# Memory keys and values inside heads 2 and 3 of the attention, the w_glu unit in head 5

## The chip, the cores and the metric

The kernel runs on 8 cores of one Trainium2 chip, all with the same program. Its time is the device time of the slowest core, in microseconds; the median over runs is compared.

## The reference

One layer of a hybrid decoder for a prompt of 4096 tokens and one new token for each of eight sequences, all in fp32:

```python
xn = rmsnorm(x, g_norm); z = xn @ w_in            # 1024 wide, cut into:
q, k, v, f, gate_a, u, gate_s, q_m, gate_m = split(z)
fox = softmax(q k / 8 + c_q - c_k, causal) v      # 6 heads of 64; c: sums of log_sigmoid(f + b_f)
ssm = s5_scan(u)                                  # 24 groups, complex state
m = rmsnorm(mem_prompt, g_mem)                    # 256 memory tokens
mem_k, mem_v = split(m @ w_mem_kv)                # outputs too
mem = softmax(q_m mem_k / 8) mem_v                # 4 heads of 64
s = gelu(ssm); s = s * sigmoid(s @ w_glu + b_glu)
y = rmsnorm(x + concat(fox * silu(gate_a), s * silu(gate_s), mem * silu(gate_m)) @ w_out, g_final)
```

The new token does the same against a paged cache of 1024 past tokens and a cache of memory keys and values. Each core owns every eighth prompt token (512) and one new token, and makes the keys, values and scan states of all tokens itself.

## The kernel before

It has four stages, each written as one program for each engine. In the first (`project`, up to some 618 us) x is multiplied by w_in in blocks of 512 tokens, each product split into high and low halves, with the S5 scan beside it. The second is the attention (`fox`), which runs in the same engine programs behind the projection. The third, `memory_and_new_token`, starts behind a barrier of all engines at some 827 us and holds the w_glu unit, the memory keys and values, the memory attention and the new token's attention. The fourth, `mix_out`, multiplies by w_out from some 919 us.

**The attention.** `fox.tensor` goes through 6 heads `h` of 32 key tiles `kb` (128 keys). For each tile TensorE makes scores for the core's queries (L1763 to 1765) into one of three score banks of PSUM, banks 0 to 2, ScalarE makes the exponentials (L1695, `probs`), which VectorE and GpSimd add up. The tiles are taken in runs of four: four tiles of scores, then the sums over the values of the run before (L1780, in banks 6 or 7). Later tiles have fewer queries, so the widths fall from 512 columns to 16. Between the scores stands the first pass of the next head (`first_pass`, L1730 and 1732, in banks 3 and 4), which gives the row maxima to VectorE. Bank 5 is used briefly in each head: for turning the maxima (`turn_maxima`, L1741) at tile 28, and for the fold of the head before behind the second run (`fold`, L1797), from which VectorE's `finish` normalises and gates the head's result. The scores of tile n + 3 go into the bank of tile n, so they wait for its exponential.

All instructions of an engine run in the order in which the program issues them. SyncE loads, in one queue, head h + 2's keys and values during head h (`load_keys`, a half of the keys when half and all of head h's scores are made), then stores head h's result (`store`, L1501, when it is gated). The parts of a loop turn that wait for head h's end run while head h + 1 is computed. GpSimd gathers the pages of the past (`past.gather`) in heads 2 to 5, two in each, at tiles 11 and 27.

**The block behind it.** SyncE loads the memory tokens, w_mem_kv, the new token's rows, then w_out. TensorE makes the unit (`mx.unit`, L1912 and 1916), turns the memory tokens that VectorE has normalised (L2233), multiplies them by w_mem_kv (L2239), turns the keys (L2246) and begins the memory attention's scores (L2256). VectorE, in order, does `later_pages`, squares, turned tokens, `scores_and_maxima` of the new token (L2027 to 2040), `mx.gated_unit` (L1937 to 1941), the copies of keys and values (L2172, 2174), and a loop over four query tiles into which the new token's further steps are woven: `below_maxima` (L2046) stands at the end of the first turn and waits for GpSimd's reduction of the maxima over all partitions (L2147). ScalarE splits w_out's high halves (L1945), GpSimd the low ones (L1949).

Of the kernel before, what the change touches and what calls it, by code (L numbers as in the profile page):

```python
# [55 lines left out]
XR = 4  # L56
# [587 lines left out]
def project(nc, c, a, o, s5, gates, y_own, ys, fx):  # L644
# [36 lines left out]
    with ExitStack() as s:  # L681
# [447 lines left out]
        def _(act):  # L1129
# [63 lines left out]
            for b in range(NB):  # L1193
                for n in range(first[b], first[b + 1]):
# [160 lines left out]
def fox(nc, c, a, o, past, mx, at_front, at_s5, at_drive, at_x):  # L1355
# [16 lines left out]
    PRE_IN = 28  # L1372
    busy = range(2 * RUN + 1, 2 * RUN + 3)
# [55 lines left out]
    def cuts(h):  # L1429
        return late_cut if h == 0 else pre_cut  # L1430

# [54 lines left out]
    def sync(sp):  # L1486
# [36 lines left out]
        sp.wait_ge(mx.p_in, 32)  # L1523

# [56 lines left out]
    def gpsimd(pool):  # L1581
        def add_head(h):
            for kb in POOL_TILES:
# [11 lines left out]
                if 2 <= h < 2 + NPG // 2 and kb % (NT // 2) == NT // 2 - 5:  # L1595
                    past.gather(pool, a, 2 * (h - 2) + kb // (NT // 2))
# [35 lines left out]
    def vector(dve):  # L1632
# [16 lines left out]
        def finish(h):  # L1649
            dve.wait_ge(folded, h + 1)  # L1650
            dve.reciprocal(rec[:], c.bank[5][:, HQ:2 * HQ]).then_inc(o_rec, 1)
# [3 lines left out]
            dve.tensor_tensor(on[:], c.bank[5][:, 0:HQ], rec[:], M_).then_inc(o_norm, 1)  # L1655
# [25 lines left out]
    def scalar(act):  # L1681
        act.activation(c.warm[:], c.minus_half[:, 0:1], ACT.Exp)
        for h in range(NF):
            for kb in range(NT):
# [10 lines left out]
                act.activation(p[:, n % PS, q0:], score_bank(n)[:, q0:OWN], ACT.Exp, bias=c.negc[:, h, kb:kb + 1]).then_inc(ex, 1)  # L1695
                if h and kb == RUN:
# [11 lines left out]
        mx.gelus(act)  # L1708

    fx.scalar = scalar  # L1710
# [25 lines left out]
    def turn_maxima(pe, h):  # L1736
        pe.wait_ge(nm_done, QT * (h + 1))
        if h >= 2:
            pe.wait_ge(o_norm, h - 1)
        for r in range(QT):  # L1740
# [6 lines left out]
    def tensor(pe):  # L1747
# [35 lines left out]
        def fold(h):  # L1783
# [9 lines left out]
            for r in range(2):  # L1793
                rows, half = slice(HD * r, HD * (r + 1)), slice(HQ * r, HQ * (r + 1))
                for w, x, t0, start, stop in ((halves[:], osb[:], 0, True, True), (ones, acc[:, h % 2], HQ, True, False),
                                              (ones, acc_pool[:, h % 2], HQ, False, True)):
                    mm = pe.matmul(c.bank[5][rows, t0:t0 + HQ], w, x[:, half], start=start, stop=stop, skip_group_check=True)  # L1797
# [58 lines left out]

class OutWeights:
# [4 lines left out]
    def __init__(self, nc, sb, y_own, ys, par):  # L1862
# [7 lines left out]

        self.fox_og = sb("fox_og", [P, 2, OWN // 2])
        self.fox_stored = [nc.alloc_semaphore(f"fox_stored{j}") for j in range(2)]

    def place(self, nc, s):

        def sb(name, shape, dt=F32):
            return s.enter_context(nc.sbuf_tensor(name, shape, dt))

        NKS = self.NKS
# [3 lines left out]
        self.sig = sb("mx_sig", [P, NKS, OWN])  # L1883
        self.sgs = sb("mx_sgs", [P, NKS])
        self.am = sb("mx_am", [P, 5, OWN])
        self.gf, self.xs = sb("g_fin", [P, D]), sb("mx_xs", [1, D])
        (self.m_in, self.xs_in, self.w_in, self.w_hi, self.w_split, self.glu_done, self.sig_done, self.s_done,
         self.s_glu, self.s_sig, self.s_step) = (nc.alloc_semaphore("mx_" + n) for n in (
             "m_in", "xs_in", "w_in", "w_hi", "w_split", "glu", "sig", "s", "s_glu", "s_sig", "s_step"))
# [15 lines left out]
    def unit(self, pe, c):  # L1905
# [3 lines left out]
        pe.wait_ge(self.gelu, 2)  # L1909
        for e in range(NKS):  # L1910
            for k in range(NKS):
                mm = pe.matmul(c.bank[e][:], self.wg[:, k, e * P:(e + 1) * P], self.y_own[:, k], start=(k == 0), stop=(k == NKS - 1))  # L1912
            mm.then_inc(self.glu_done, 1)
        for e in range(NKS):
            for k in range(NKS):
                mm = pe.matmul(c.bank[3][:, e:e + 1], self.wg[:, k, e * P:(e + 1) * P], self.ys[:, k:k + 1], start=(k == 0), stop=(k == NKS - 1),
                               skip_group_check=True)
        mm.then_inc(self.s_glu, 1)
# [6 lines left out]
    def unit_gates(self, act, c):  # L1925
        act.wait_ge(self.p_in, 32)
# [630 lines left out]
```

## Time and profile before

| | us |
|---|---|
| median of 3 runs | 1001.06 (996.73 to 1003.75) |
| the profiled execution | 990.67 |
| its span, slowest core (core 5) | 988.8 |
| spans of the eight cores | 969.1 to 988.8 |
| TensorE busy in it | 902.6 (91%) |

The times of rows are those of the profiled execution on its slowest core, counted from the first instruction. A name such as "banks<-y_own,w_glu" says what an instruction writes and reads; "x18" says that a row stands for 18 instructions that follow each other; the bracket is the idle time of the engine just before it and what ended it.

### The profile page before, as it was taken

The numbers are of one execution on the slowest core, as the hardware profiler recorded it, in microseconds if no ns is written. First come the engines' busy times: TensorE is split into PE (matmuls) and PEld (weight loads), VectorE is DVE, ScalarE is ACT, GpSimd is POOL, SyncE is SP. The second block draws the span as 40 slices with busy tenths as digits, with TensorE's granted clock in tenths as the row PEclk, the third lists the DMA queues.
The fourth block names the chain that finished last, engine by engine and source line by source line (L and its number), as shares of the span: only waits on it lengthen the run. The fifth ranks groups of instructions, "written<-read, shape, count | busy, mean of one in ns | idle before, by whom it ended". The sixth has DMA issues, their size and how long they took to land. (4 is left out here: it accounts for less than half of the span.)

```text
span 988.8 us, 14385 instructions; the slowest of 8 cores (969.1 to 988.8 us)
## 1 busy us (share of the span) xinstructions
PE 902.6 (91%) x5446; PEld 693.1 (70%) x5446; DVE 585.9 (59%) x961; ACT 305.7 (31%) x612; POOL 143.2 (14%) x214
## 2 busy tenths in 40 slices
PE   6989999999998999999988979999999996856897
PEld 6869888798887988888766757666566663335684
DVE  6555275573745647367787735677778853775323
ACT  6442251412314123142242210444444353041200
POOL 1136400000000000000001000221233340033000
PEclk9998999999999999999989989999999997755787
DMA  8435143351432724438174876598589315820211
GB/s 228 171 99 130 55 138 80 99 139 67 129 77 88 140 70 132 70 113 180 33 182 142 84 196 158 116 211 178 127 197 204 87 33 157 253 67 1 64 43 64
DMA packets 113613, 118.75 MB, mean 120 GB/s; under 512 B 66814, under 2 KB 82792, under 8 KB 112010
## 3 DMA queue, kind: packets, MB, share of 16 engines
q1 hardware_dynamic: 109498, 110.38, 45.3%
q10 hardware_dynamic: 2736, 4.29, 1.6%
q0 software_dynamic: 1312, 3.18, 1.4%
q8 instruction: 43, 0.70, 0.3%
q14 instruction: 24, 0.20, 0.1%
HBM read 84.00 MB, written 33.81 MB: 119 GB/s over the span
## 5 line engine op out<-in xcount | busy, mean ns | idle before, releaser
L1275 PE MATMUL banks<-x_hi,w_hi 128*128 128x512 f32 x488 | 196.9, 403 | 7.1 <-DVE x_lo L914 4.7
L1275 PE MATMUL banks<-x_lo,w_hi 128*128 128x512 f32 x488 | 194.4, 398 | 0.0
L1275 PE MATMUL banks<-x_hi,w_lo 128*128 128x512 f32 x488 | 194.2, 398 | 0.0
L1275 PE MATMUL banks<-w_hi,x_hi 128*128 128x390 f32 x256 | 97.5, 381 | 24.3 <-DVE x_lo L914 22.3
L1695 ACT ACTIVATE probs<-banks,negc 128x512 f32<-128x512 f32 (+7 forms) x192 | 86.4, 480 | 100.2 <-PE banks L1765 91.2
L1275 PEld LDWEIGHTS banks<-x_hi,w_hi 128*128 128x128 f32 x488 | 93.0, 191 | 30.8 <-issue 6.3
L1275 PEld LDWEIGHTS banks<-x_hi,w_lo 128*128 128x128 f32 x488 | 92.9, 190 | 22.1
L1275 PEld LDWEIGHTS banks<-x_lo,w_hi 128*128 128x128 f32 x488 | 92.9, 190 | 20.7 <-issue 0.2
L1617 DVE TENSOR_REDUCE part_max<-banks 128x1 f32<-128x512 f32 x120 | 79.9, 685 | 34.0 <-PE banks L1732 16.8
L1275 PE MATMUL banks<-w_hi,x_lo 128*128 128x390 f32 x256 | 90.9, 355 | 0.0
L1275 PE MATMUL banks<-w_lo,x_hi 128*128 128x390 f32 x256 | 90.9, 355 | 0.0
L990 DVE TENSOR_TENSOR u_stage<-banks,rstd_rows 128x512 f32<-128x512 f32 x24 | 28.1, 1172 | 79.3 <-PE banks L1275 78.1
L942 POOL TENSOR_TENSOR rstd<-mean_sq,minus_half 128x4 f32<-128x4 f32 x9 | 9.7, 1081 | 450.2 <-DVE mean_sq L970 450.2
L1275 PEld LDWEIGHTS banks<-w_hi,x_hi 128*128 128x128 f32 x256 | 51.0, 199 | 34.0 <-DVE x_lo L914 20.4
L1763 PE MATMUL banks<-qhi,k_hi_lo 128*128 128x512 f32 (+7 forms) x192 | 71.4, 373 | 0.0
L1647 DVE TENSOR_TENSOR prob_sums<-prob_sums,probs 128x480 f32<-128x480 f32 (+21 forms) x132 | 60.3, 457 | 11.0 <-ACT probs L1695 5.8
L1730 PE MATMUL banks<-k_one,qone 66*128 66x512 f32 x120 | 57.1, 492 | 10.4 <-DMA k_one<-khi_t 5.9
L914 DVE SCALAR_TENSOR_TENSOR x_lo<-x_raw,par,x_hi 128x512 fp32r<-128x512 f32 x72 | 50.7, 749 | 25.6 <-ACT x_hi L909 25.6
L1764 PE MATMUL banks<-qlo,k_one 66*128 66x512 f32 (+7 forms) x192 | 58.9, 307 | 0.0
L1780 PE MATMUL banks<-probs,v_tok 128*64 128x512 f32 (+29 forms) x384 | 57.6, 406 | 0.0
L909 ACT ACTIVATE x_hi<-x_raw,par 128x512 fp32r<-128x512 f32 x72 | 48.0, 716 | 30.5 <-DMA x_raw<-in_x_t 30.4
L1275 PEld LDWEIGHTS banks<-w_hi,x_lo 128*128 128x128 f32 x256 | 51.1, 200 | 2.0 <-issue 1.7
(372 smaller groups left out, 1422.6 us busy)
## 6 DMA issues: line engine op xcount, KB each, us to landing
x_raw<-in_x_t SPq DMA_DIRECT2D x72, 256.0 KB, 5.2
w_lo_raw<-in_w_in SPq DMA_DIRECT2D x4, 1536.0 KB, 9.8
out_v_all<-v_stage SPq DMA_DIRECT2D x32, 192.0 KB, 3.5
u_ft<-u_stage SPq DMA_DIRECT2D x24, 256.0 KB, 2.0
u_chunks<-u_ft SPq DMA_DIRECT2D x64, 96.0 KB, 4.1
k_one<-khi_t SPq DMA_DIRECT2D x24, 256.0 KB, 5.5
k_hi_lo<-khi_t SPq DMA_DIRECT2D x12, 512.0 KB, 12.5
k_hi_lo<-klo_t SPq DMA_DIRECT2D x12, 512.0 KB, 14.7
```

Source lines behind the costliest of these rows:

```text
L909: act.activation(xhi[:, n % NSLOT], xin[:, n % XR], ACT.Copy, scale=gn[:, k:k + 1]).then_inc(hi_done, 1)
L914: dve.scalar_tensor_tensor(xlo[:, n % NSLOT], xin[:, n % XR], gn[:, k:k + 1], xhi[:, n % NSLOT].bitcast(F32), M_, S_).then_inc(lo_done, 1)
L942: pool.tensor_tensor(rstd[:, b % 2], rin[:], c.minus_half[:, 0:TB // P], ALU.pow).then_inc(rstd_done, 1)
L990: dve.tensor_tensor(ust[:], bank[:].rearrange("p (n t) -> p t n", t=STEP), rbc[:].rearrange("p (n t) -> p t n", t=STEP), M_).then_inc(dve_ ...
L1275: mm = pe.matmul(dst, lhsT, rhs, start=(k == 0 and ws is whi and xs is xhi), stop=(k == KD - 1 and ws is wlo))
L1617: dve.tensor_reduce(pm[:, h % 2, r, ch:ch + 1], pre_bank(h, n)[:], AX.X, ALU.max).then_inc(pre_max, 1)
L1647: dve.tensor_tensor(acc[:, h % 2, q0:], acc[:, h % 2, q0:], p[:, n % PS, q0:], A_).then_inc(added, 1)
L1695: act.activation(p[:, n % PS, q0:], score_bank(n)[:, q0:OWN], ACT.Exp, bias=c.negc[:, h, kb:kb + 1]).then_inc(ex, 1)
L1730: mm = pe.matmul(bank[:], q_of(h)[2][:, r * P:(r + 1) * P], kones[h % 2][ch // 2][:, TB * (ch % 2):TB * (ch % 2 + 1)], start=True, stop=True)
L1763: pe.matmul(bank[:, q0:OWN], ksts[j][:, keys], qhi[:, q0:], start=True, stop=False)
L1764: pe.matmul(bank[:, q0:OWN], kones[j][P * kb // QD][:, P * kb % QD:P * kb % QD + P], qlo[:, q0:], start=False, stop=True)
L1780: pe.matmul(c.bank[6 + h % 2][HD * half:HD * (half + 1), q0:OWN], vs[h % 2][:, kb, :], p[:, n % PS, q0:], start=(kb < 2), stop=(kb >= NT - ...
```

## The change

The memory keys and values are made inside the attention. A class `Memory` loads the memory tokens and w_mem_kv in head 0's turn of SyncE's loop, squares the tokens during head 1 (ScalarE, at tiles 20, 22, 24 and 26), turns them in bank 5 during head 2 (TensorE, with ScalarE copying them back), and multiplies them by w_mem_kv in heads 2 and 3. Row scales are put on with the copies out of PSUM. The results are stored in head 3's turn, the new token's rows and the memory caches loaded in head 4's. The unit is made in head 5, in banks 3 to 6; its GELU goes behind the last block of the projection and its sigmoids behind the attention. The last head's fold takes bank 0. The gathers of pages move to heads 4 and 5, four in each. The block behind the attention begins with the load of w_out, the new token's products and the memory attention's scores. Names in SBUF are placed anew; `mix_out` computes as before.

```diff
                     take(n)
+                    if b == NTB and i == 11:
+                        act.wait_ge(s5.y_out, 3 * NTB)
+                        act.wait_ge(s5.s_out, 2)
+                        fx.gelus(act)
...
+    def fold_bank(h):
+        return c.bank[5 if h + 1 < NF else 0]
...
+            if h == 0:
+                mem.load(sp, a)
+            if h == 3:
+                mem.store(sp, o)
+            if h == 4:
+                sp.wait_ge(sc, NT * (h + 1))
+                mem.load_new(nc, sp, a, o)
             store(h)
...
-                if 2 <= h < 2 + NPG // 2 and kb % (NT // 2) == NT // 2 - 5:
-                    past.gather(pool, a, 2 * (h - 2) + kb // (NT // 2))
+                if h == mem.TURN_HEAD and kb == POOL_TILES[0]:
+                    mem.scale(pool)
+                if h == mem.LAST_HEAD + 1 and kb == POOL_TILES[0]:
+                    pool.wait_ge(mem.copies, mem.KEYS_AT)
+                if h > mem.LAST_HEAD and kb in POOL_TILES[0::2]:
+                    past.gather(pool, a, NPG // 2 * (h - mem.LAST_HEAD - 1) + POOL_TILES.index(kb) // 2)
...
+                if h == mem.SQ_HEAD and kb in mem.SQ_TILES:
+                    mem.square(act, mem.SQ_TILES.index(kb))
+                if h == mem.TURN_HEAD and kb in mem.COPY_TILES:
+                    mem.copy_turned(act, mem.COPY_TILES.index(kb))
+                if h == mem.TURN_HEAD and kb == mem.FIRST_COPY:
+                    mem.take(act, 0)
+                if h == mem.LAST_HEAD and kb == mem.SECOND_COPY:
+                    mem.take(act, 1)
+                if h == mem.LAST_HEAD and kb == mem.KEYS_COPY:
+                    mem.take_keys(act)
...
-        mx.gelus(act)
-
-    fx.scalar = scalar
+        mx.unit_gates(act, c, mem.sig)
+
+    fx.scalar, fx.gelus = scalar, mx.gelus
...
+                    if h == mem.TURN_HEAD and kb in mem.TURN_TILES:
+                        if kb == mem.TURN_TILES[0]:
+                            pe.wait_ge(o_norm, h)
+                        mem.turn(pe, mem.TURN_TILES.index(kb))
+                    if h == mem.TURN_HEAD and kb in mem.FIRST_TILES:
+                        i = mem.FIRST_TILES.index(kb)
+                        mem.project(pe, 0, 2 * i, 2 * i + 2)
+                    if h == mem.LAST_HEAD and kb in mem.SECOND_TILES:
+                        i = mem.SECOND_TILES.index(kb)
+                        if i == 0:
+                            pe.wait_ge(o_norm, h)
+                        mem.project(pe, 1, 2 * i, 2 * i + 2)
+                    if h == mem.LAST_HEAD and kb == mem.KEYS_TILE:
+                        mem.turn_keys(pe)
+                    if h == NF - 1 and kb in UNIT_TILES:
+                        i = UNIT_TILES.index(kb)
+                        if i == mx.NKS - 1:
+                            pe.wait_ge(o_norm, h)
+                        mx.unit(pe, c, i)
+                    if h == NF - 1 and kb == UNIT_TILES[-1] + 1:
+                        mx.new_unit(pe, c)
...
+    SQUARES, TURNS = 4, KD // 2
+    SQ_HEAD, TURN_HEAD, LAST_HEAD = 1, 2, 3
+    SQ_TILES = (20, 22, 24, 26)
+    TURN_TILES, COPY_TILES = (13, 15, 17, 19), (14, 16, 18, 20)
+    FIRST_TILES, FIRST_COPY = range(21, 25), 26
+    SECOND_TILES, SECOND_COPY, KEYS_TILE, KEYS_COPY = range(13, 17), 19, 21, 23
+    XT_AT, KV_AT, KEYS_AT = SQUARES + KD, SQUARES + KD + MT, SQUARES + KD + MT + 1
+    NEW_IN = 16 * 12
...
+    def load(self, sp, a):
+        sp.dma_start(self.x[:], a["mem_prompt"].rearrange("o (t p) d -> p (o t) d", p=P)).then_inc(self.in_, 16)
+        sp.dma_start(self.w[:], a["w_mem_kv"].rearrange("o (k p) n -> p (o k) n", p=P)).then_inc(self.in_, 16)
...
+    def square(self, act, n):
+
+        t, half = divmod(n, 2)
+        act.wait_ge(self.in_, 32)
+        act.activation(self.kv[:, n % 2], self.x[:, t, D // 2 * half:D // 2 * (half + 1)], ACT.Square,
+                       accum_out=self.square_sums[:, n:n + 1]).then_inc(self.copies, 1)
+
...
+    def turn(self, pe, j):
+
+        if j:
+            pe.wait_ge(self.copies, self.SQUARES + 2 * j)
+        else:
+            pe.wait_ge(self.in_, 32)
+        for i in range(2):
+            for t in range(self.MT):
+                k = 2 * j + i
+                tr = pe.transpose(self.c.bank[5][:, (2 * i + t) * P:(2 * i + t + 1) * P], self.x[:, t, k * P:(k + 1) * P], self.c.ident[:])
+        tr.then_inc(self.products, 1)
+
+    def copy_turned(self, act, j):
+
+        act.wait_ge(self.products, j + 1)
+        for i in range(2):
+            k = 2 * j + i
+            act.activation(self.x[:, :, k * P:(k + 1) * P], self.c.bank[5][:, 2 * i * P:2 * (i + 1) * P].rearrange("p (t q) -> p t q", q=P),
+                           ACT.Copy, scale=self.gm[:, k:k + 1]).then_inc(self.copies, 1)
+
+    def project(self, pe, t, k0, k1):
+        if k0 == 0:
+            pe.wait_ge(self.copies, self.XT_AT)
+        for k in range(k0, k1):
+            mm = pe.matmul(self.c.bank[5][:], self.x[:, t, k * P:(k + 1) * P], self.w[:, k, :], start=(k == 0), stop=(k == KD - 1))
+        if k1 == KD:
+            mm.then_inc(self.products, 1)
+
+    def take(self, act, t):
+        act.wait_ge(self.products, self.TURNS + t + 1)
+        act.wait_ge(self.scaled, 3)
+        act.activation(self.kv[:, t, :], self.c.bank[5][:], ACT.Copy, scale=self.rstd[:, t:t + 1]).then_inc(self.copies, 1)
+
+    def turn_keys(self, pe):
+        pe.wait_ge(self.copies, self.KV_AT)
+        for b in range(2):
+            for t in range(self.MT):
+                tr = pe.transpose(self.c.bank[5][:, b * NMEM + t * P:b * NMEM + (t + 1) * P], self.kv[:, t, b * P:(b + 1) * P], self.c.ident[:])
+        tr.then_inc(self.products, 1)
+
+    def take_keys(self, act):
+        act.wait_ge(self.products, self.TURNS + self.MT + 1)
+        act.activation(self.kt[:].rearrange("p a n -> p (a n)"), self.c.bank[5][:], ACT.Copy).then_inc(self.copies, 1)
...
-            pool.wait_ge(step, MT + 1)
-            pool.tensor_tensor(rstd[:], rin[:], c.minus_half[:, 0:MT], ALU.pow).then_inc(powed, 1)
             pool.wait_ge(at, MAX_AT)
             pool.partition_all_reduce(mxa[:], rmax[:], P, bass.bass_isa.ReduceOp.max).then_inc(pool_, 1)
...
             later_pages(dve)
-            dve.wait_ge(x_in, 16)
-            for t in range(MT):
-                dve.tensor_tensor_reduce(junk[:], x[:, t, :], x[:, t, :], 1.0, 0.0, M_, A_, ss[:, t:t + 1]).then_inc(step, 1)
-                dve.wait_ge(step, t + 1)
-            dve.tensor_scalar(rin[:], ss[:], 1.0 / D, EPS, M_, A_).then_inc(step, 1)
-            dve.wait_ge(powed, 1)
-            for t in range(MT):
-                dve.tensor_scalar(x[:, t, :], x[:, t, :], rstd[:, t:t + 1], None, M_).then_inc(step, 1)
-            dve.wait_ge(loaded, 16)
-            for k in range(KD):
-                dve.wait_ge(pe1, k + 1)
-                dve.tensor_scalar(xt[:, k, :], c.bank[4 + k % 4][:, 0:NMEM], gm[:, k:k + 1], None, M_).then_inc(step, 1)
-            for t in range(MT):
-                if t == 0:
-                    scores_and_maxima(dve)
-                    mx.gated_unit(dve)
-                dve.wait_ge(pe1, KD + t + 1)
-                dve.tensor_copy(kv[:, t, :], c.bank[4 + t][:]).then_inc(step, 1)
-            dve.wait_ge(pe1, KD + MT + 1)
-            dve.tensor_copy(kt[:].rearrange("p a n -> p (a n)"), c.bank[0][:]).then_inc(step, 1)
+            scores_and_maxima(dve)
+            mx.gated_unit(dve)
...
-            mx.unit(pe, c)
-            pe.wait_ge(step, 2 * MT + 1)
-            for k in range(KD):
-                if k >= 4:
-                    pe.wait_ge(step, 2 * MT + 1 + k - 3)
-                for t in range(MT):
-                    tr = pe.transpose(c.bank[4 + k % 4][:, t * P:(t + 1) * P], x[:, t, k * P:(k + 1) * P], c.ident[:])
-                tr.then_inc(pe1, 1)
-            pe.wait_ge(step, 2 * MT + 1 + KD)
             later_log_f(pe)
-            for t in range(MT):
-                for k in range(KD):
-                    mm = pe.matmul(c.bank[4 + t][:], xt[:, k, t * P:(t + 1) * P], w[:, k, :], start=(k == 0), stop=(k == KD - 1))
-                mm.then_inc(pe1, 1)
-            pe.wait_ge(step, 2 * MT + 1 + KD + MT)
-            pe.wait_ge(mx.sig_done, mx.NKS)
-            pe.wait_ge(mx.s_sig, mx.NKS)
-            for b in range(2):
-                for t in range(MT):
-                    tr = pe.transpose(c.bank[0][:, b * NMEM + t * P:b * NMEM + (t + 1) * P], kv[:, t, b * P:(b + 1) * P], c.ident[:])
-            tr.then_inc(pe1, 1)
-            pe.wait_ge(step, 2 * MT + 2 + KD + MT)
-            pe.wait_ge(q_in, 16)
+            pe.wait_ge(mem.new_in, mem.NEW_IN)
```

SyncE's queue while head 1 is computed, before (v_tok and gate_a are of head 2, mix_t is head 0's result, k_one head 3's keys):

```order
L1455 DMA v_tok_64<-out_v_all 128x32x64
L1489 DMA gate_a<-gate_t 64x256 x2
L1501 DMA mix_t<-fox_og 64x256 x2
L1541 DMA k_one_0_61<-negc_rows 1x1024
L1528 DMA k_one_0_61<-khi_t 64x1024
```

and now:

```order
L1463 DMA v_tok_79<-out_v_all 128x32x64
L1497 DMA gate_a<-gate_t 64x256 x2
L1950 DMA mem_x<-in_mem_prompt 128x2x1024
L1951 DMA mem_w<-in_w_mem_kv 128x8x512
L1509 DMA mix_t<-fox_og 64x256 x2
L1557 DMA k_one_0_76<-negc_rows 1x1024
L1544 DMA k_one_0_76<-khi_t 64x1024
```

Two transfers stand between the gates and the store of head 0's result.

ScalarE's exponentials of head 1 from tile 20 on, before:

```order
L1695 ACTIVATE probs<-banks,negc 128x192
L1695 ACTIVATE probs<-banks,negc 128x176
L1695 ACTIVATE probs<-banks,negc 128x160
L1695 ACTIVATE probs<-banks,negc 128x144
L1695 ACTIVATE probs<-banks,negc 128x128
```

and now:

```order
L1715 ACTIVATE probs<-banks,negc 128x192
L1979 ACTIVATE mem_kv,mem_small<-mem_x 128x512
L1715 ACTIVATE probs<-banks,negc 128x176
L1715 ACTIVATE probs<-banks,negc 128x160
L1979 ACTIVATE mem_kv,mem_small<-mem_x 128x512
L1715 ACTIVATE probs<-banks,negc 128x144
L1715 ACTIVATE probs<-banks,negc 128x128
```

The squares (their sums go into mem_small) stand behind every second exponential.

TensorE at the beginning of the block behind the attention, before:

```order
L2225 UNCONDITIONAL_BRANCH
L1912 MATMUL banks<-y_own,w_glu 128x512 x9
L1916 MATMUL banks<-y_sample,w_glu 128x1 x9
L2233 MATMUL banks<-ident,mem_x 128x128 x16
L2087 MATMUL banks<-past_lf,lower_strict 128x48
L2088 MATMUL banks<-at_lfx,ones 128x48
L2239 MATMUL banks<-mem_w,mem_xt 128x512 x16
L2246 MATMUL banks<-ident,mem_kv 128x128 x4
L2256 MATMUL banks<-mem_kt,mem_q 128x256 x8
```

and now:

```order
L2343 UNCONDITIONAL_BRANCH
L2249 MATMUL banks<-past_lf,lower_strict 128x48
L2250 MATMUL banks<-at_lfx,ones 128x48
L2353 MATMUL banks<-mem_kt,mem_q 128x256 x8
L2369 MATMUL banks<-ident,mem_p 128x128 x8
```

Of seven groups ahead of the memory attention's scores two small ones are left.

## Rows read from the trace of the kernel before

**Rows 1.** Stages: start:end, length, busy us of the five engines, PEclk, DMA share, GB/s.

```profile
660.00:693.00 33.00, 32.11 (x209) 20.40 (x208) 25.68 (x52) 14.99 (x33) 5.32 (x8) 1.00 0.91 188
...
827.00:868.00 41.00, 35.59 (x94) 17.73 (x94) 24.78 (x45) 6.68 (x10) 1.59 (x2) 0.74 0.85 257
```

**Rows 2.** Waits of ScalarE, 615 to 822: waiter, releaser: us, times, longest.

```profile
ACT probs L1695 <- PE banks L1765: 91.2, 80, 4.3
ACT L1682 <- DVE own_stage L1010: 16.0, 1, 16.0
```

**Rows 3.** Waits of TensorE, the same stretch.

```profile
PE banks L1730 <- DVE part_max L1617: 3.9, 9, 0.6
```

**Rows 4.** TensorE's timeline, block behind the attention: start us, us, instruction.

```profile
827.21 9.76 PE L1912 MATMUL banks<-y_own,w_glu 128*128 128x512 f32 x18 [6.13 <-PEq L2462]
836.81 2.38 PE L1916 MATMUL banks<-y_sample,w_glu 128*128 128x1 f32 x18
839.05 1.25 PE L2233 MATMUL banks<-ident,mem_x 128*128 128x128 f32 x8
```

**Rows 5.** VectorE's timeline in the same block.

```profile
827.19 1.37 DVE L2020 TENSOR_TENSOR at_lfx<-at_lfx,past_lf 128x6 f32<-128x6 f32 x7
...
849.61 3.36 DVE L2027 TENSOR_TENSOR at_prod<-past_k,at_q 128x3072 f32<-128x3072 f32 x1 [6.41 <-DMA at_mv<-in_cache_mem_v]
...
860.41 0.16 DVE L2040 TENSOR_REDUCE at_row_max<-at_ms 128x4 f32<-128x8 f32 x1
...
867.15 0.69 DVE L2174 COPY mem_kt<-banks 128x512 f32<-128x512 f32 x1 [1.21 <-PE banks L2246]
870.01 1.29 DVE L2179 TENSOR_REDUCE mem_nmax<-banks 128x2 f32<-128x512 f32 x2 [2.16 <-PE banks L2256]
...
876.50 1.68 DVE L2046 TENSOR_TENSOR at_sc<-at_sc,at_max 128x48 f32<-128x48 f32 x1
```

**Rows 6.** GpSimd's timeline there.

```profile
860.71 0.87 POOL L2147 PARTITION_ALL_REDUCE at_max<-at_row_max  x1 [24.10 <-DVE at_row_max L2040]
875.77 9.61 POOL L1949 TENSOR_TENSOR wo_lo<-wo_lo_raw,wo_hi 128x1024 fp32r<-128x1024 f32 x4 [14.20 <-issue]
```

**Rows 7.** SyncE's queue, end of head 0's turn (head 1 is computed).

```profile
672.24 5.62 SPq L1489 DMA_DIRECT2D gate_a<-gate_t  x2
677.90 1.20 SPq L1501 DMA_DIRECT2D mix_t<-fox_og  x2
```

**Rows 8.** DMA issues of 827 to 830: count, KB, us to landing.

```profile
mem_w<-in_w_mem_kv SPq DMA_DIRECT2D x1, 2048.0 KB, 12.5
```

**Rows 9.** ScalarE's timeline in head 1, tiles 20 to 22.

```profile
680.69 1.27 ACT L1695 ACTIVATE probs<-banks,negc 128x192 f32<-128x192 f32 x3 [1.63 <-PE banks L1765]
```

**Rows 10.** TensorE's timeline, scores of head 1's tile 24, first pass of head 3.

```profile
682.96 0.33 PE L1763 MATMUL banks<-qhi,k_hi_lo 128*128 128x128 f32 x1
...
690.17 0.48 PE L1730 MATMUL banks<-k_one,qone 66*128 66x512 f32 x1
```

**Rows 11.** TensorE's timeline, a first pass beside the projection.

```profile
579.48 0.80 PE L1730 MATMUL banks<-k_one,qone 66*128 66x512 f32 x1 [5.12 <-DMA k_one<-khi_t]
```

**Rows 12.** Two short stretches, columns as in rows 1.

```profile
579.40:585.00 5.60, 5.52 (x13) 3.52 (x14) 3.33 (x6) 0.00 (x0) 0.00 (x0) 0.50 0.86 171
832.00:836.00 4.00, 4.00 (x11) 1.76 (x10) 2.64 (x5) 2.56 (x3) 0.12 (x1) 1.00 0.97 273
```

**Rows 13.** TensorE's timeline, 832.3 to 836.3 alone.

```profile
832.09 4.46 PE L1912 MATMUL banks<-y_own,w_glu 128*128 128x512 f32 x10
```

**Rows 14.** All engines' timeline behind the last scores.

```profile
815.44 0.60 ACT L1707 ACTIVATE o_parts<-banks 128x512 f32<-128x512 f32 x1 [0.50 <-PE banks L1780]
...
816.05 1.28 ACT L1922 ACT_TABLE_LOAD   x1
...
817.35 1.48 ACT L1922 ACTIVATE y_own<-y_own 128x1536 f32<-128x1536 f32 x1
...
823.37 0.43 DVE L1660 TENSOR_TENSOR fox_og<-on,gate_a 128x256 f32<-128x256 f32 x1
```

More of the change, by code:

```diff
@@ L1372, in fox @@
     PRE_IN = 28
+    UNIT_TILES = (12, 15, 18)
     busy = range(2 * RUN + 1, 2 * RUN + 3)
@@ L1650, in finish @@
             dve.wait_ge(folded, h + 1)
-            dve.reciprocal(rec[:], c.bank[5][:, HQ:2 * HQ]).then_inc(o_rec, 1)
+            dve.reciprocal(rec[:], fold_bank(h)[:, HQ:2 * HQ]).then_inc(o_rec, 1)
             dve.wait_ge(o_rec, h + 1)
@@ L1654, in finish @@
                 dve.wait_ge(o_gated, h)
-            dve.tensor_tensor(on[:], c.bank[5][:, 0:HQ], rec[:], M_).then_inc(o_norm, 1)
+            dve.tensor_tensor(on[:], fold_bank(h)[:, 0:HQ], rec[:], M_).then_inc(o_norm, 1)
             dve.wait_ge(o_norm, h + 1)
@@ L1739, in turn_maxima @@
             pe.wait_ge(o_norm, h - 1)
+        if h == mem.TURN_HEAD + 1:
+            pe.wait_ge(mem.copies, mem.XT_AT + 1)
+        if h == mem.LAST_HEAD + 1:
+            pe.wait_ge(mem.copies, mem.KEYS_AT)
         for r in range(QT):
@@ L1796, in fold @@
                                               (ones, acc_pool[:, h % 2], HQ, False, True)):
-                    mm = pe.matmul(c.bank[5][rows, t0:t0 + HQ], w, x[:, half], start=start, stop=stop, skip_group_check=True)
+                    mm = pe.matmul(fold_bank(h)[rows, t0:t0 + HQ], w, x[:, half], start=start, stop=stop, skip_group_check=True)
             mm.then_inc(folded, 1)
@@ L1882, in place @@
         self.wlo, self.wraw = raw_view(nc, s, "wo_lo", [P, KD, D])
[L1883 to L1889, printed above, removed]
+        self.sig = mem.sig
+        at = placer(nc, mem.at_x + 34 * 1024)
+        self.am = at("mx_am", [P, 5, OWN])
+        self.gf, self.xs = at("g_fin", [P, D]), at("mx_xs", [1, D])
+        (self.m_in, self.xs_in, self.w_in, self.w_hi, self.w_split, self.s_done, self.s_step) = (
+            nc.alloc_semaphore("mx_" + n) for n in ("m_in", "xs_in", "w_in", "w_hi", "w_split", "s", "s_step"))
     def load_unit(self, nc, sp, a, c):
@@ L1903, in load_weights, with unit @@
         sp.dma_start(self.xs[:], a["x_sample"]).then_inc(self.xs_in, 16)
-    def unit(self, pe, c):
+    def unit(self, pe, c, e):
         NKS = self.NKS
@@ L1909, in unit, with new_unit @@
         pe.wait_ge(self.gelu, 2)
+        for k in range(NKS):
+            mm = pe.matmul(c.bank[3 + e][:], self.wg[:, k, e * P:(e + 1) * P], self.y_own[:, k], start=(k == 0), stop=(k == NKS - 1))
+        mm.then_inc(self.glu_done, 1)
+    def new_unit(self, pe, c):
+        NKS = self.NKS
         for e in range(NKS):
             for k in range(NKS):
[L1912 to L1916, printed above, removed]
+                mm = pe.matmul(c.bank[6][:, e:e + 1], self.wg[:, k, e * P:(e + 1) * P], self.ys[:, k:k + 1], start=(k == 0), stop=(k == NKS - 1),
                                skip_group_check=True)
-        mm.then_inc(self.s_glu, 1)
+        mm.then_inc(self.glu_done, 1)
     def gelus(self, act):
@@ L1999, in memory_and_new_token @@
         t0 = sb("at_t0", [P, 3])
-        at_in, m_in, at, pe_, act_, pool_ = (sem("at_" + n) for n in ("loaded", "m_in", "step", "pe", "act", "pool"))
+        at, pe_, act_, pool_ = (sem("at_" + n) for n in ("step", "pe", "act", "pool"))
         LFX_AT, MAX_AT, EXP_AT, SUM_AT, NORM_AT = NPG, NPG + 12, NPG + 16, NPG + 18, NPG + 23
-        z = c.zs[0]
         block = s.enter_context(nc.Block())
@@ L2106, in values @@
             mm.then_inc(pe_, 1)
[L2108 to L2117 removed]
         def new_gates(act):
[L2120 removed]
+            act.wait_ge(mem.new_in, mem.NEW_IN)
             act.activation(zg[:], gcol[:], ACT.Silu).then_inc(act_, 1)
@@ L2208, in _ @@
         def _(act):
-            mx.unit_gates(act, c)
             new_gates(act)
```

163 lines of the change are left out of this document (90 added, 73 removed).

## The prediction

> **What bounds the kernel now.** I read the view by stages first. In a stretch inside head 1 of the attention TensorE is busy 32.1 of 33.0 us at a granted clock of 1.00, and no other engine is above 26 [rows 1]. The waits say the same from both sides: over the attention ScalarE waits 91.2 us for the score matmuls, 80 times [rows 2], while the longest entry for TensorE is 3.9 us, 9 waits for VectorE's maxima [rows 3]. So TensorE is the bound there, and what is put on it is paid.
>
> The block behind the attention is another regime. Its first 41 us hold the w_glu unit, the memory tokens' transposes and their product with w_mem_kv, one behind the other on TensorE [rows 4]; what follows goes from engine to engine. On VectorE the new token's dot products wait for the queue until 849.61, the memory keys are copied at 867.15 and the first row maxima of the memory attention come at 870.01 [rows 5]. On GpSimd the reduction over all partitions starts at 860.71 and the next instruction at 875.77 [rows 6]. VectorE goes on below these maxima at 876.50 [rows 5]. The change takes work from the second regime, where it stood on a chain, and gives it to the first, where TensorE is full.
>
> **The change part by part.** Durations are those of the profiled execution (990.67 us, span 988.8 on its slowest core); the sum of differences is then put on the median, 1001.06, since that execution lies below all three timed runs.
>
> (a) *The wait for the memory tokens in head 1.* SyncE now issues the 3 MB of memory tokens and w_mem_kv between head 2's gates, whose issues end at 672.24 + 5.62 = 677.86, and head 0's store [rows 7]. Before, the second of these two transfers took 12.5 us from issue to landing [rows 8]. So both are in at about 690.5; values and gates are still in the queue, and I take 691. At the 273 GB/s that ran beside the old load [rows 12] it would be 689.4, at the 188 GB/s of this stage [rows 1] 694.6: the bounds. ScalarE's first square stands behind the exponential of tile 20 and waits for both transfers. The exponentials of tiles 20 to 22 run as one group from 680.69, some 0.42 us each [rows 9], so ScalarE is at the square at 681.1 and stands still for 9.9 us. Behind it are queued the exponentials of tiles 21 on. There are three score banks: the scores of tile 24, at 682.96 before [rows 10], need the bank of tile 21, so TensorE stands from there until 691 + 0.6 for the square (by an activation of the same 128x512 [rows 14]) + 0.4 for the exponential = 692.0. That is 9.0 us (7.4 to 12.6). The other three squares are 0.6 us each between short tiles on which ScalarE has little slack: 1.0 (0 to 1.8). After a wait of 5.12 us TensorE's next matmul of 512 columns took 0.80 us [rows 11] and the 5.6 us that follow were at a granted clock of 0.50, the lower level, 1.2 GHz [rows 12]; half a speed for that long costs up to 2.8 us, and I take 2. Together 12 us (7 to 17).
>
> (b) *Memory keys and values in heads 2 and 3.* Added on TensorE: 20 transposes, at 1.25 us for 8 [rows 4] 3.1 us; 32 product instructions, at 4.46 us for 10 at full clock [rows 13] 14.3 us. The four groups of transposes share bank 5 and each waits for ScalarE's copies of the group before, which stand one exponential and two copies behind the last score; such a round lasts 1 to 1.5 us with part of it behind the tile's own scores, and a few of TensorE's waits for the maxima [rows 3] will be absorbed. I take +1.5 (0 to 4). ScalarE's copies lie in its waits for TensorE [rows 2], GpSimd's three small operations beside everything, and the stores of the results wait only on SyncE, behind head 5's values. Sum 18.9 (15 to 21).
>
> (c) *The unit in head 5.* 18 instructions of the same form, 8.0 us, and the new token's column products, 2.4 [rows 4]: 10.4 (9 to 11). Head 5 has no first pass of a next head woven in, but its TensorE rows still stand ahead of ScalarE's.
>
> (d) *What I cost at nothing.* The GELU (two instructions and a table load) goes where ScalarE waited 16.0 us for VectorE's last staging copy [rows 2]; without that cover it would be the 1.28 of the table load and the 1.48 of the GELU itself [rows 14], 2.8 us. The sigmoids come behind the last partial sums' copy, which ends at 816.04; with a table load and three activations of that copy's 0.60 us they end near 820, and VectorE's gating of head 5's result was at 823.37 [rows 14]; uncovered they are 3 us. The gathers of pages, now four in each of heads 4 and 5, end with the same tile as before. Head 5's loads of the new token are issued on SyncE after head 4's scores, when nothing but head 4's and 5's stores is behind them. The last fold in a score bank changes no time.
>
> (e) *What the later block saves.* It began on TensorE at 827.21 [rows 4]; call its start 827.0. The dot products need no landing any more. Their chain from 849.61 to the end of the last row maximum at 860.57 is 10.96 us [rows 5]; behind the later pages' sums, which end at 828.56 [rows 5], the maxima are ready at 839.5, and the reduction, by the 15.1 us between its start and GpSimd's next instruction [rows 6], is through at 854.7. The gated unit (six products of the keys' copy's size, 0.69 us each [rows 5], 4.1 us) goes in between, and the memory attention's first maxima come at 843.6 instead of 870.01, 26.4 earlier. But VectorE's step below the maxima stood at 876.50 and can't be before 854.7: 22 us earlier. w_out, before queued behind the 3 MB, is now issued at the block's start and has landed when ScalarE is through with the first exponentials. What follows is the same work in the same order. So the gain is 22: up to 26.4 if VectorE finds other work at that wait, 17 if the split of w_out or the first exponentials are late now.
>
> Sum: 12 + 18.9 + 10.4 - 22 = +19.3, **1020 us**.
>
> **The rivals.** *R1, the other side: TensorE has room.* Its ends in the profile are modelled, its weight loads are busy for only 20.4 of the 33.0 us [rows 1], so the 29 us of (b) and (c) could go into gaps between matmuls. Then 12 - 22 = -10: 991. It decides if more than half of the added 29 us are hidden together with the stall's after-effects. Against it stand ScalarE's 91.2 us of waits [rows 2]: if TensorE had room, the scores would come sooner. In the Trainium skill, the page "Perfetto Trace Analysis", section "Identifying the Most-Contended Engine", says that a matmul busy share is no good measure of how close one is to the roofline and that the weight loads' share is a better one. By that rule a third of the stage is open and 991 is the time; by the rows on waits it isn't. Chance 0.1, half of it under 991.
>
> *R2: the memory tokens are there in time,* or ScalarE's queue is far enough behind that the square finds them: (a) is 0 and the sum 18.9 + 10.4 - 22 = +7.3, 1008. For it: head 1's tiles may run later than in this execution, and the stall is a matter of 10 us in the order of two queues. Against: all of the 12.5 us were seen on an empty queue [rows 8]. Chance 0.2.
>
> *R3: the 3 MB delay head 3's keys as well.* Their first part was issued right behind the store [rows 7] and is needed by the first pass around 690.17 [rows 10]; now it stands behind the 3 MB. If TensorE itself stood until 692, it needs them at some 700, and they have landed; if the queue takes to 695 and the key parts another 5 to 8 us, TensorE waits a second time, some 6 us: 1026. The Trainium skill's page "DMA: Bandwidth & Descriptors", section "Queues, rings and completion order", says that each pair of a queue and an engine has a ring of its own, and that within one the descriptors start in order; by it the keys can't pass the 3 MB. The trace agrees: 2 MB at 273 GB/s [rows 12] would be 7.7 us, and the 12.5 us of the second transfer [rows 8] are nearer to the 11.5 of all 3 MB. Chance 0.12.
>
> **How the numbers follow.** Forecast (the sum with its terms inside their bounds, 1012 to 1030) 0.55, R2 0.2, R3 0.12, R1 0.1, the rest 0.03. A measurement of this kernel can tell about 1%, 991 to 1011, from no change. Slower by over 1%: the forecast, R3 and a little of the rest, 0.68; within 1%: R2 and half of R1, 0.25; faster 0.07. For the range I leave out R1 and the far ends: from 1003, R2 with (b) at its low end, to 1033, R3 with (a) at its high one.
>
> **What would show it.** In the changed kernel's profile: one wait of ScalarE near 10 us for w_mem_kv's load, ahead of a square in head 1; TensorE standing still there about 9 us with a lower granted clock behind it; heads 2 and 3 longer by 19 us together and head 5 by 10; the later block from its start to the output matmuls about 70 us, with VectorE waiting a few us for GpSimd's maxima. The forecast is wrong if the tokens land before tile 20's exponential, if heads 2, 3 and 5 keep their length, or if the later block is bound by something that didn't move.

## The result and the profile after

The changed kernel is slower: ratio 1.0183 to the kernel before (95% interval 1.0159 to 1.0208), that is +18 us on 1000. (The medians, 1007.38 and 999.54 us, also hold executions in which cores ran disturbed; the ratio leaves these out.) Forecast was +19. The total agrees; the terms agree less well, as the stages show.

The profiled execution's slowest core is core 1, span 1009.2 us. First the waits of ScalarE there, 615 to 860, which answer to [rows 2]:

```profile
ACT probs L1715 <- PE banks L1799: 120.9, 85, 6.4
ACT mem_kv L1979 <- DMA mem_w<-in_w_mem_kv: 13.1, 1, 13.1
```

and of TensorE, to [rows 3]:

```profile
PE banks L1797 <- ACT probs L1715: 12.9, 3, 12.3
...
PE banks L1999 <- ACT mem_x L2007: 1.0, 2, 0.6
```

ScalarE stands once for 13.1 us in front of the first square, TensorE for 12.3 us behind it; all eight cores have this wait (ScalarE 9.7 to 13.1 us, TensorE 8.9 to 12.3). The copies between the transposes (L1999) cost TensorE 1.0 us. ScalarE's timeline in head 1, which answers to [rows 9], shows what is queued behind the wait:

```profile
679.92 0.42 ACT L1715 ACTIVATE probs<-banks,negc 128x192 f32<-128x192 f32 x1 [1.63 <-PE banks L1799]
693.44 0.63 ACT L1979 ACTIVATE mem_kv<-mem_x 128x512 f32<-128x512 f32 x1 [13.10 <-DMA mem_w<-in_w_mem_kv]
```

and TensorE's, to [rows 10], the scores of tile 24 and a first-pass product behind them:

```profile
681.22 1.02 PE L1814 MATMUL banks<-probs,v_tok 128*64 128x256 f32 x8
694.51 0.48 PE L1797 MATMUL banks<-qhi,k_hi_lo 128*128 128x128 f32 x1 [12.26 <-ACT probs L1715]
...
695.09 0.78 PE L1760 MATMUL banks<-k_one,qone 66*128 66x512 f32 x1
```

The 512-column product of the first pass takes 0.78 us here and took 0.48 in [rows 10]. The stretches of core 1 (columns as in rows 1) say how long that lasts:

```profile
685.00:700.00 15.00, 5.49 (x23) 4.15 (x25) 2.86 (x7) 4.57 (x15) 0.84 (x2) 0.55 0.83 200
700.00:720.00 20.00, 20.00 (x79) 12.11 (x76) 8.51 (x19) 6.79 (x13) 2.72 (x6) 0.50 0.37 80
...
725.00:730.00 5.00, 5.00 (x28) 2.77 (x27) 3.75 (x6) 2.14 (x5) 0.90 (x1) 1.00 0.00 0
```

and core 2's:

```profile
700.00:720.00 20.00, 19.39 (x117) 11.79 (x117) 15.18 (x28) 10.28 (x21) 4.77 (x8) 1.00 0.47 106
```

On core 1 the granted clock (third column from the end) stays at 0.50, the lower level, until some 723 us, with TensorE busy all the time: 79 instructions in the 20 us in which core 2, back at 1.00, makes 117. The load, too, took longer than I had taken (the issue's landing in us, to [rows 8]):

```profile
mem_w<-in_w_mem_kv SPq DMA_DIRECT2D x1, 2048.0 KB, 17.6
```

In the block behind the attention, VectorE's timeline answers to [rows 5]:

```profile
895.99 0.16 DVE L2202 TENSOR_REDUCE at_row_max<-at_ms 128x4 f32<-128x8 f32 x1
...
900.25 1.28 DVE L2301 TENSOR_REDUCE mem_nmax<-banks 128x2 f32<-128x512 f32 x2
...
906.74 0.83 DVE L2208 TENSOR_TENSOR at_sc<-at_sc,at_max 128x48 f32<-128x48 f32 x1
```

and GpSimd's to [rows 6]:

```profile
896.29 0.87 POOL L2287 PARTITION_ALL_REDUCE at_max<-at_row_max  x1 [24.03 <-DVE at_row_max L2202]
905.15 9.61 POOL L2129 TENSOR_TENSOR wo_lo<-wo_lo_raw,wo_hi 128x1024 fp32r<-128x1024 f32 x4 [8.00 <-ACT wo_hi L2125]
```

VectorE goes below the maxima (L2208) without any wait, 10.5 us after the reduction began, and what GpSimd waited for at its next instruction was ScalarE's high half of w_out. So the reduction takes at most 8.9 us (896.29 to 905.15). In the kernel before, ScalarE made w_out's first two high halves here:

```profile
872.69 2.00 ACT L1945 ACTIVATE wo_hi<-wo_lo_raw 128x1024 fp32r<-128x1024 f32 x2
```

So the first was ready at some 873.7, 13 of the 15.1 us after that reduction's start [rows 6]; what held GpSimd for the last 2 us isn't shown.

The stages, from TensorE's timelines (the start of each head's first scores to that of the next; median of the eight cores of each profile):

| us | before | after | early_load | late_squares | early_split | units_back | two_part_load | lows_behind |
|---|---|---|---|---|---|---|---|---|
| head 1 | 33.3 | 50.0 | 36.0 | 33.2 | 34.0 | 34.8 | 34.8 | 33.2 |
| head 2 | 34.8 | 51.4 | 45.2 | 55.0 | 45.4 | 45.2 | 44.5 | 45.2 |
| head 3 | 34.0 | 39.3 | 39.3 | 39.4 | 39.3 | 39.3 | 39.3 | 39.3 |
| head 4 | 34.8 | 34.1 | 34.9 | 34.5 | 34.5 | 35.2 | 34.6 | 34.9 |
| head 5, to its last scores | 23.3 | 34.9 | 32.8 | 34.8 | 36.7 | 23.4 | 23.6 | 23.4 |
| block to the output products | 91.5 | 66.2 | 65.8 | 65.5 | 66.0 | 67.5 | 67.1 | 57.2 |

Before to after: +16.7, +16.6, +5.3, -0.7, +11.6 and -25.3, together +24. The output products add -4: four cores of the profile of before took 52 us for them at a mean granted clock near 0.8, the other four 45, like those of after. That shows up on some cores of other kernels' profiles too and isn't the change's.

### The profile page after: what moved, and what is told of

It is laid out like the page before. It is cut to its first block and busy times, and to the rows that moved or that the text cites. A ratio compares the mean times of both kernels' runs of the same rounds, so it can differ in the third digit from the quotient of the medians.

```text
span 1009.2 us, 14391 instructions; the slowest of 8 cores (994.3 to 1009.2 us)
## 1 busy us (share of the span) xinstructions
PE 905.2 (90%) x5446; PEld 694.3 (69%) x5446; DVE 575.9 (57%) x943; ACT 312.7 (31%) x631; POOL 143.2 (14%) x216
## 5 line engine op out<-in xcount | busy, mean ns | idle before, releaser
L1797 PE MATMUL banks<-qhi,k_hi_lo 128*128 128x512 f32 (+7 forms) x192 | 79.8, 416 | 12.9 <-ACT probs L1715 12.9
L1797 PEld LDWEIGHTS banks<-qhi,k_hi_lo 128*128 128x128 f32 x192 | 41.4, 215 | 37.0 <-issue 22.6
L1760 PE MATMUL banks<-k_one,qone 66*128 66x512 f32 x120 | 59.3, 511 | 6.7 <-DMA k_one<-khi_t 3.3
L1798 PE MATMUL banks<-qlo,k_one 66*128 66x512 f32 (+7 forms) x192 | 63.4, 330 | 0.0
L1814 PE MATMUL banks<-probs,v_tok 128*64 128x512 f32 (+29 forms) x384 | 63.2, 439 | 0.0
```

What stands on the lines that cost most here:

```text
L1760: mm = pe.matmul(bank[:], q_of(h)[2][:, r * P:(r + 1) * P], kones[h % 2][ch // 2][:, TB * (ch % 2):TB * (ch % 2 + 1)], start=True, stop=True)
L1797: pe.matmul(bank[:, q0:OWN], ksts[j][:, keys], qhi[:, q0:], start=True, stop=False)
L1798: pe.matmul(bank[:, q0:OWN], kones[j][P * kb // QD][:, P * kb % QD:P * kb % QD + P], qlo[:, q0:], start=False, stop=True)
L1814: pe.matmul(c.bank[6 + h % 2][HD * half:HD * (half + 1), q0:OWN], vs[h % 2][:, kb, :], p[:, n % PS, q0:], start=(kb < 2), stop=(kb >= NT - ...
```

## The experiments

All start from the changed kernel. "Ratio" is to the kernel before, run on the same chip.

**early_load.** The 3 MB ahead of head 2's values.

```diff
                 load_keys(sp, h + 2, 1)
+                if h == 0:
+                    mem.load(sp, a)
                 load_values(h + 2)
-            if h == 0:
-                mem.load(sp, a)
```

> The changed kernel with one move: SyncE issues the 3 MB of memory tokens and w_mem_kv ahead of head 2's values instead of behind its gates, some 15 to 20 us sooner. Theory: ScalarE's wait for them (13.1 us on the slowest core of the changed kernel) and TensorE's 12.3 us go, and with them the stretch at half the granted clock that follows it in heads 1 and 2 (some 10 us); the ratio to the kernel before falls from 1.018 to 0.995 (0.990 to 1.000). Rival: the low clock in head 2 comes from the added transposes and copies themselves; then only 12 us go and the ratio is 1.006.

Measured: ratio 0.992 (0.985 to 0.999). Against the changed kernel's 1.018 that is some 26 us of 1000 (17 to 36 by the ends of the two intervals), more than the 12 for which TensorE stood. In head 2 the transposes and products are those of the changed kernel, and six cores run it in 44 to 45 us instead of some 51: most of the rest was the clock. Two cores weren't free of it. TensorE's waits on core 4 and a stretch behind them:

```profile
PE banks L1797 <- ACT probs L1715: 3.8, 1, 3.8
```

```profile
690.00:700.00 10.00, 10.00 (x44) 6.53 (x44) 3.54 (x9) 3.53 (x7) 0.77 (x2) 0.50 0.99 215
```

and on core 2:

```profile
PE banks L1797 <- ACT probs L1715: 0.3, 2, 0.2
```

```profile
690.00:700.00 10.00, 10.00 (x59) 5.86 (x57) 7.49 (x13) 3.56 (x7) 2.16 (x2) 1.00 0.62 128
```

The stand of 3.8 us was followed by the lower clock, the waits of 0.3 us in all were not; core 4 then took 41.9 and 51.3 us for heads 1 and 2, core 2 33.8 and 45.2.

**late_squares.** `SQ_HEAD = 2`, `SQ_TILES = (4, 6, 8, 10)`; GpSimd's scale at `POOL_TILES[4]`.

> The changed kernel with the load where it was, but ScalarE's four squares in head 2 behind tiles 4, 6, 8 and 10 instead of head 1's tiles 20 to 26 (GpSimd's scale at tile 19 of head 2). Theory (the cost is the wait of ScalarE in front of its own exponentials): as the early load, 0.995. Rival (the 3 MB in SyncE's queue ahead of head 3's keys cost too): slower than the early load by 3 us or more, with TensorE waiting for k_one in head 2.

Measured: 1.002 (0.995 to 1.009). Head 1 is as before, but head 2 is 55 us. The rival holds: the run is some 10 us of 1000 above early_load, though the intervals just overlap, and TensorE's waits on core 2, 650 to 760,

```profile
PE banks L1760 <- DMA k_one<-khi_t: 6.4, 1, 6.4
```

are for head 3's keys, which stand behind the 3 MB, and the lower clock follows this wait as well (a stretch of the same core):

```profile
690.00:700.00 10.00, 9.91 (x33) 5.75 (x34) 4.78 (x8) 3.96 (x8) 0.57 (x1) 0.50 1.02 216
```

Six cores have such a wait, of 2.1 to 6.4 us. In the changed kernel TensorE waits for these keys on no core: it comes to them later, by the stall of head 1.

**load_ahead_of_gates.** `mem.load` between `load_v` and `load_gates` of head 2.

> The changed kernel with the 3 MB issued between head 2's values and its gates, whose issues take 5.3 us: a smaller dose. The wait of ScalarE should be 7 to 8 us instead of 13. Theory, if TensorE's clock falls after the shorter stand as well: ratio 1.012. Rival, if a stand of some 6 us leaves the clock at its upper level: 1.002, since the half-speed stretch goes too.

Measured: 1.0145 (1.007 to 1.022), head 1 at 47.4 us in the median. By time it isn't told apart from the changed kernel, as the intervals overlap. The dose came out little smaller: ScalarE waited 6.6 to 12.0 us by core, not the 7 to 8 expected. But the rival falls: the two cores on which TensorE stood for the shortest time, 5.7 and 5.8 us, ran at 0.50 behind it, for some 8 and 29 us, and took 44 us for head 1.

**early_load_unit_back.** As early_load, with the prompt's unit in the block again:

```diff
         def _(pe):
+            mx.unit(pe, c, 0)
             later_log_f(pe)
+            for e in range(1, mx.NKS):
+                mx.unit(pe, c, e)
```

> The early load, and the w_glu unit for the prompt tokens back at the start of the block behind the attention (its 9 products on TensorE, 3 sigmoids on ScalarE; the new token's unit stays in head 5). Theory: head 5 gets shorter by 8 to 10 us, and in the block the products lie beside VectorE's 12 us of new-token dot products, in which TensorE had nothing to do: 8 us less than the early load, ratio 0.987 (0.983 to 0.992). Rival: the block starts at the lower clock, the unit takes 14 us there and pushes the memory attention's scores; then nothing is gained, 0.995.

Measured: 0.989 (0.980 to 0.998). Head 5 lost 2 to 12 us by core (32.8 to 29.9 in the median) and the block didn't grow (65.8). The new token's columns stayed in head 5, and on six cores the clock fell behind them. By time it isn't told apart from early_load, so theory and rival stay undecided here.

**early_split.** As early_load, with a semaphore each for tokens and w_mem_kv; the squares wait for the tokens.

```diff
-        act.wait_ge(self.in_, 32)
+        act.wait_ge(self.in_x, 16)
```

> The early load, with a semaphore of its own for each of the two transfers, so that ScalarE's squares wait for the 1 MB of tokens alone and w_mem_kv is waited for by TensorE's first product in head 2. In the early load two cores still waited 3.5 and 4.6 us in head 1, TensorE stood 2.7 and 3.8 us there and then ran at half the granted clock for some 20 us (head 1 40 to 42 us, head 2 52, against 34 and 45 on the others). Theory: no core waits now, all have some 34 and 45 us, and the slowest core gains some 8 us: ratio 0.985 (0.978 to 0.992). Rival: the low clock comes without a stand, then some cores keep 40 and 52 us and the ratio stays at 0.992.

Measured: 0.996 (0.991 to 1.0004), so not the gain expected. No core waits for the tokens in head 1 any more (33.2 to 34.9 us), but three waited 1.4 to 3.9 us in head 2 for head 3's keys, which still stand behind the 3 MB, and took 50 to 54 us for it.

**units_back** and **units_back_again.** As early_split, the whole unit in the block, the new token's products first.

> As early_split, with the whole w_glu unit, prompt and new token, at the start of the block behind the attention (the memory part of the change alone, without its stall). Theory: head 5 is back at 23 us from 33 to 37, the block from its start to the output products stays within 3 us of 66, since VectorE's chain of dot products covers TensorE there: 10 us under early_split, ratio 0.974 (0.968 to 0.982). Rival: the new token's products first make the block's scores late, and the block grows by 6 us or more: 0.98 or above.

> units_back once more, beside the one with the two transfers apart: 0.979 (0.970 to 0.988).

Measured: 0.979 (0.969 to 0.990) and 0.989 (0.982 to 0.995); the second interval lies above the 0.974 expected. Head 5 is back at 23.4 us in the median and the block is at 67.5 instead of 66.0: what the unit cost in the attention is saved, and the block hides all but 1.5 us of it. In the second run's profile five cores waited 1.0 to 3.4 us for head 3's keys and took 52 to 54 us for head 2.

**new_unit_back.** As early_split, only the new token's unit in the block.

> As early_split, with only the new token's unit (9 products of one column, 2.15 us on TensorE) back at the start of the block; the prompt's unit stays in head 5. In the runs so far the granted clock fell to 0.50 within a us or two behind these one-column products on most cores, and the rest of head 5 ran at it. Theory: without them the clock stays at its upper level to the end of head 5, and head 5 loses 4 to 7 us instead of the 2.15 of the products alone: 5 us under early_split, ratio 0.980. Rival: the fall has another cause (the short tiles at the head's end); then 2 us, 0.983.

Measured: 0.996 (0.991 to 1.002): by time no difference from early_split. By the profile the granted clock fell to 0.50 for most of the last 10 us of head 5 on four of eight cores of the changed kernel and on five of early_split's, and here on none (two show it in the last 2 us). Core 1 of the changed kernel, TensorE's timeline and the stretch behind:

```profile
854.52 2.82 PE L2089 MATMUL banks<-y_own,w_glu 128*128 128x512 f32 x6
857.43 2.15 PE L2097 MATMUL banks<-y_sample,w_glu 128*128 128x1 f32 x18
```

```profile
861.00:871.00 10.00, 10.00 (x54) 8.34 (x56) 2.48 (x9) 4.04 (x12) 3.99 (x6) 0.50 0.20 55
```

The cores with the fall took 37 us for head 5, those without 32.8, here all 30.8 to 32.4.

**two_part_load.** As units_back, with w_mem_kv's load behind the first half of head 3's keys.

```diff
                 load_keys(sp, h + 2, 0)
+                if h == 1:
+                    mem.load_w(sp, a)
```

> units_back with the two transfers apart: the 1 MB of tokens early, behind head 2's keys, and the 2 MB of w_mem_kv behind the first half of head 3's keys, so that these keys no longer stand behind 3 MB. In early_split three cores waited 1.4 to 3.9 us for k_one in head 2 and then took 50 to 54 us for it instead of 45. Theory: all cores have 33 to 35 us in head 1 and 44 to 46 in head 2; the slowest core gains some 4 us on units_back, ratio 0.975 (0.967 to 0.983). Rival: w_mem_kv now comes too late for head 2's tile 21, or the second half of head 3's keys does, and TensorE stands there: no gain, 0.979 or above.

Measured: 0.983 (0.978 to 0.989). In the profile TensorE waits for a DMA in head 2 on no core; six have 43.6 to 45.2 us there, two ran at a lower clock from head 0 on. The time isn't told apart from units_back.

**lows_behind** and **lows_behind_again.** As two_part_load, and GpSimd's low halves wait:

```diff
             pool.wait_ge(pool_, 1)
+            pool.wait_ge(norm_done, NM * QT)
             for k in range(KD):
```

> two_part_load with GpSimd's eight low halves of w_out held back until VectorE has scaled the last query tile's probabilities. In all runs VectorE's scaling of four 128x256 tiles takes 1.14 us while GpSimd is idle (first query tile) and 4.92, 3.27 and 5.06 us in the next three, beside GpSimd's products of 128x1024. Theory: the two hold each other up; all four sets take 1.14 to 1.3 us now, VectorE's chain gets 9 us shorter, GpSimd's eight (2.4 us each, some 19 us) end about when the values are through, and the block loses 5 to 9 us of its 66: ratio 0.976. Rival: GpSimd's halves now end last and the output products start no sooner: 0.983, or later if they push it.

> lows_behind once more, since the runs of the kernel before beside it scattered too far for an interval: 0.974 (0.966 to 0.982), by the 10 us that the block lost in its profile, on 0.9834 for two_part_load.

Measured: medians 985.9 against 1008.7 us of the kernel before beside it, without an interval; again 0.983 (0.977 to 0.989). VectorE's scaling in two_part_load, core 0,

```profile
863.28 1.14 DVE L2308 TENSOR_SCALAR mem_p<-mem_p,mem_rtot 128x256 f32<-128x256 f32 x4
...
870.78 4.92 DVE L2308 TENSOR_SCALAR mem_p<-mem_p,mem_rtot 128x256 f32<-128x256 f32 x4
...
886.19 5.06 DVE L2308 TENSOR_SCALAR mem_p<-mem_p,mem_rtot 128x256 f32<-128x256 f32 x4
```

beside GpSimd's

```profile
865.41 9.62 POOL L2128 TENSOR_TENSOR wo_lo<-wo_lo_raw,wo_hi 128x1024 fp32r<-128x1024 f32 x4 [9.40 <-ACT wo_hi L2124]
...
885.81 4.77 POOL L2128 TENSOR_TENSOR wo_lo<-wo_lo_raw,wo_hi 128x1024 fp32r<-128x1024 f32 x2 [1.52 <-ACT wo_hi L2124]
```

and in lows_behind, core 0, VectorE's and then GpSimd's:

```profile
855.88 1.14 DVE L2309 TENSOR_SCALAR mem_p<-mem_p,mem_rtot 128x256 f32<-128x256 f32 x4
860.31 1.14 DVE L2309 TENSOR_SCALAR mem_p<-mem_p,mem_rtot 128x256 f32<-128x256 f32 x4
...
869.79 1.14 DVE L2309 TENSOR_SCALAR mem_p<-mem_p,mem_rtot 128x256 f32<-128x256 f32 x4
```

```profile
871.08 19.31 POOL L2128 TENSOR_TENSOR wo_lo<-wo_lo_raw,wo_hi 128x1024 fp32r<-128x1024 f32 x8 [22.47 <-DVE mem_p L2309]
```

All sets take 1.14 us now, GpSimd's eight as long as ever (19.31), and the block is 56 to 58 us on every core of both profiles instead of 67. The time doesn't show these 10 us: the ratio is no better than two_part_load's 0.983, measured on another chip, and 0.974 was expected. Why stays open, as the two weren't run side by side.

## Why the prediction was right in sum and where it was not

- **The wait in head 1: right in place and mechanism.** Forecast 9.9 us for ScalarE and 9.0 (7.4 to 12.6) for TensorE, measured 13.1 and 12.3 on the slowest core. The landing was mis-sized: 12.5 us was the row of an empty queue, here it took 17.6; the bound by this stage's 188 GB/s was the better value.
- **The clock behind it: the step that failed.** I took 2 us (0 to 2.8) from one 5.6 us stretch [rows 12]. Measured: some 30 us at the lower level on core 1. Heads 1 and 2 took 104.2 us there and 79.3 in a kernel without the stall (two_part_load's medians, squares included). So the term (a), forecast at 12, is about 25 on this core, and less the stand of 12.3 the clock cost some 12.6 of it, six times what I took. Core 2, back at full clock by 700, took 91.2: there (a) is the 12 of the forecast. I had read how long the lower clock lasts from one short stretch; in the changed kernel it lasted from 8 to 30 us.
- **Heads 2 and 3: right.** Forecast 18.9 (15 to 21); without the stall 45.2 + 39.3 against 34.8 + 34.0 before, 15.7. TensorE was full, so the added products are paid nearly whole (15.7 of 17.4 us of instructions), and units_back shows the same for head 5. R1 falls. By the rule of the Trainium skill's page "Perfetto Trace Analysis", section "Identifying the Most-Contended Engine", weight loads busy for 20.4 of 33 us left a third open; these runs don't agree, the waits on TensorE [rows 2] do.
- **Head 5: the term right, the clock missed again.** Forecast 10.4; 9.5 on four cores, 14 on the four where the clock fell behind the one-column products.
- **What costs nothing: right.** Head 0 begins at some 622 us in the one and 623 in the other and is 30.1 us long in both; the stretch from the last scores to the block is 13.2.
- **The later block: right in direction, wrong in its reason.** Forecast -22, since GpSimd's 15.1 us [rows 6] were read as the reduction, while for 13 of them w_out's first high half wasn't there yet. The reduction takes at most 8.9 us, nothing waits for it, and the gain is 25 us in the median (91.5 to 66.2), near the 26.4 that I had as the upper end.
- **The sum.** By the medians of the stages, heads 1 and 2 gave +33 where (a) and head 2's share of (b) had some 23, head 3 +5 where some 8 were due, head 5 +12 instead of 10, the block -25 instead of -22, and the products' -4 was no part of the change. So +18 by the ratio and +19.3 in the forecast agree by luck: the clock's cost, too low by 10, met a block and a head 3 that each came out 3 us better, and the 4 of the products.
- **R2** is what early_load tests: with the tokens in time, and so without the clock's cost, I had +7; the ratio is -8 (-15 to -1). Heads 2 and 3 and the block each came out 3 us better than my terms and the products' 4 to 6 us were no term of mine; the rest of the difference is within the interval. **R3** was a real wait, hidden by the larger one in this kernel and shown in late_squares. Moving 2 of the 3 MB behind the first half of these keys (two_part_load) removed the wait. The Trainium skill's page "DMA: Bandwidth & Descriptors", section "Queues, rings and completion order", says that each DMA engine takes the descriptors of a ring in the ring's order; this agrees.

So the change was slower for where it put its load and its one-column products, not for the idea: with the tokens loaded early, w_mem_kv behind the next keys and the unit left in the block, the memory part is faster than the kernel before by 1 to 2%.

## What to carry to other kernels

Work moved onto a full engine is paid nearly whole (15.7 of 17.4 us here); work in the shadow of another engine's chain, as the unit in the block, costs little where it is (1.5 us of some 10). A wait put into the queue of an engine that feeds TensorE can cost its length once more by the clock behind it (12.3 and 12.6 us on core 1): price a stand by what follows it, not by its length alone. Before reading a gap as an operation's duration, look at what the next instruction waited for.

## What the runs showed of the hardware

- TensorE, busy all the while, stayed at a granted clock of 0.50 for some 30 us behind a stand of 12.3 us on core 1 of the changed kernel, and for some 8 us behind one of 8.9 us on core 2 of the same execution. In early_load and late_squares the eight cores with one stand of 2.1 to 6.4 us for a load lost some 5 us or more in heads 1 and 2 beyond it (against the 79.3 of two_part_load's medians), the eight with none over 1.5 us lost less than 3. The length of the stand alone doesn't tell: stands of 1.4 us (two cores of early_split) and 0.7 us (core 3 of units_back) for head 3's keys were followed by the lower clock too, and head 2 took 50 to 53 us. Which stands bring it on, and why cores come back at different times, stay open.
- One-column products in an otherwise full stretch were followed by the lower clock on 9 of 16 cores (the changed kernel and early_split), and on none of the eight of new_unit_back, where they were moved out. They aren't the only cause: in units_back and lows_behind, without them in the attention, two cores each ran for 10 to 20 us at 0.50 from the end of head 4 on, and head 5 took 28 to 31 us there instead of 23. Why it is these cores and not others stays open.
- VectorE's scaling of 128x256 fp32 tiles takes up to four times as long beside GpSimd's products of two tensors (4.92 us against 1.14 for four). The Trainium skill's page "SBUF — State Buffer", section "Who interferes with whom", says that these two engines share a pair of ports and lock each other out; the rows of lows_behind agree for VectorE, while GpSimd's own 2.4 us an instruction didn't change.
